# Second layer's modulation products: from TensorE matmuls to GpSimd multiply-and-add with a short TensorE sum

## The edit

For each of layer 1's twelve modulation units, GpSimd multiplies the eight 128 x 512 row blocks by a per-partition scalar (a column of `cstat`) and sums them in SBUF; for the four units whose context values are needed it does so for both vectors. TensorE then only sums over the 128 partitions, with `pick` (a column of ones) as weights: 8 matmuls for the first unit of a chunk, 4 for the second, against 32 for each before. The two sums of a chunk stand after the fourth hidden block and after the down product. The units come in another order (i and i + 6 in chunk i), VectorE's bias addition moves to the chunk's end, and `modu_used`, which frees the buffer for the next load, now comes from GpSimd when all of a unit is multiplied. The sums lie in buffers that are idle then.

```diff
@@ SP, in chunk(ip, p, more)
                     if more and v in (1, 5):
 
-                        u = 2 * i + v // 4
-                        sp.wait_ge(modu_used, u + 1)
+                        sp.wait_ge(modu_used, 2 * i + v // 4 + 1)
+                        u = i + (FC - 1) * (v // 4)
                         sp.dma_start(mod_unit, ...).then_inc(modu_in, 16)
@@ GpSimd
             pool.memset(facc, 0.0).then_inc(facc_zero, 1)
+            prods = adds = 0
+
+            def product(dst, k, v):
+                return pool.tensor_scalar(dst, mod_unit[:, k, :], cstat[:, k, v:v + 1], None, ALU.mult)
+
+            for u in range(2 * (FC - 1)):
+                nv = 2 if u % 2 == 0 and u // 2 < 4 else 1
+                pool.wait_ge(modu_in, 16 * (u + 1))
+                if u >= 2:
+                    pool.wait_ge(msum_used, u - 1)
+                for v in range(nv):
+                    product(msum[u % 2][:, v, :], 0, v).then_inc(msum_step, 1)
+                adds += nv
+                for x in range(nv, nv * KD):
+                    k, v = x // nv, x % nv
+                    if x >= nv + 2:
+                        pool.wait_ge(msum_step, adds - 1)
+                    product(mprod[:, x % 2, :], k, v).then_inc(mprod_ready, 1)
+                    prods += 1
+                    pool.wait_ge(mprod_ready, prods)
+                    pool.wait_ge(msum_step, adds - nv + 1)
+                    acc = msum[u % 2][:, v, :]
+                    pool.tensor_tensor(acc, acc, mprod[:, x % 2, :], ALU.add).then_inc(msum_step, 1)
+                    adds += 1
+                pool.wait_ge(msum_step, adds)
+                pool.sem_inc(modu_used, 1)
+                pool.sem_inc(msum_ready, 1)
@@ VectorE, in chunk(ip, p, more)
                 if more:
                     rest_weights(6, ip, p)
-                    dve.wait_ge(modu_used, 3 + 2 * i)
-                    nc.vector.tensor_tensor(modr[:, bass.ds(2 * i, 2), :], ...).then_inc(modu_added, 1)
                 add_down(0, range(T), i)
...
                 if more:
                     add_down(1, range(2 * T), i)
                     rest_weights(8, ip, p)
+                    dve.wait_ge(msum_used, 2 + 2 * i)
+                    nc.vector.tensor_tensor(modr[:, bass.ds(i, 2, FC - 1), :], ...).then_inc(modu_added, 1)
@@ TensorE
+            def mod_sums(second, i):
+                pe.wait_ge(msum_ready, second + 1 + 2 * i)
+                nv = 1 if second else 2
+                for v in range(nv):
+                    for j in range(4):
+                        last = nc.tensor.matmul(PS[32 * j:32 * j + 32, 6, second * P:second * P + P], pick[:, v, :],
+                                                msum[second][:, v, j * P:j * P + P], start=(v == 0), stop=(v == nv - 1),
+                                                tile_position=(0, 32 * j), skip_group_check=True)
+                last.then_inc(msum_used, 1)
@@ in chunk(ip, p, more)
-                    if more:                       # after each pair of hidden blocks
-                        pe.wait_ge(modu_in, 16 * (half + 1) + 32 * i)
-                        if half == 0:
-                            pe.wait_ge(modu_added, 1 + i)
-                        mod_products(PS[:, 6, half * P:half * P + P], mod_unit).then_inc(modu_used, 1)
+                if more:                           # after all four hidden blocks
+                    pe.wait_ge(modu_added, 1 + i)
+                    mod_sums(0, i)
                 for half in range(2):
                     ...                            # the down product
+                if more:
+                    mod_sums(1, i)
```

More of the change, by code:

```diff
@@ L204, in backbone @@
         qsum = sb("qsum", [P, 3, 4 * T])
+        assert nc.sbuf_base - rope_g_at >= 4 * 2 * N
+        msum = [modb[:, 0, :].rearrange("p (v n) -> p v n", v=2),
+                nc.alloc_sbuf_tensor_at("msum_b", [P, 2, N], F32, offset=rope_g_at)]
+        mprod = modb[:, 1, :].rearrange("p (b n) -> p b n", b=2)
+        pick = sb("pick", [P, 2, 32])
         aTl = AT_[:, 0:2048].rearrange("p (k n) -> p k n", k=KD)
@@ L268, in backbone @@
         modu_in, modu_used, modu_added = sem("modu_in"), sem("modu_used"), sem("modu_added")
+        pick_ready, mprod_ready, msum_step, msum_ready, msum_used = (sem(n) for n in (
+            "pick_ready", "mprod_ready", "msum_step", "msum_ready", "msum_used"))
         dve_step, act_step = sem("dve_step"), sem("act_step")
@@ L585, in _ @@
             pool.memset(cstat[:, :, :], 0.0).then_inc(zeroed, 1)
+            pool.memset(pick[:, :, :], 0.0).then_inc(pick_ready, 1)
+            pool.wait_ge(pick_ready, 1)
+            for v in range(2):
+                pool.memset(pick[:, v, v:v + 1], 1.0).then_inc(pick_ready, 1)
             pool.memset(ones[:, :], 1.0).then_inc(zeroed, 1)
@@ L1349, in chunk @@
                     rest_weights(6, ip, p)
-                    dve.wait_ge(modu_used, 3 + 2 * i)
-                    nc.vector.tensor_tensor(modr[:, bass.ds(2 * i, 2), :], PS[:, 6, 0:2 * P].rearrange("p (u n) -> p u n", u=2),
-                                            biasr[:, bass.ds(2 * i, 2), :], ALU.add).then_inc(modu_added, 1)
                 add_down(0, range(T), i)
@@ L1360, in chunk @@
                     rest_weights(8, ip, p)
+                    dve.wait_ge(msum_used, 2 + 2 * i)
+                    nc.vector.tensor_tensor(modr[:, bass.ds(i, 2, FC - 1), :], PS[:, 6, 0:2 * P].rearrange("p (u n) -> p u n", u=2),
+                                            biasr[:, bass.ds(i, 2, FC - 1), :], ALU.add).then_inc(modu_added, 1)
                 else:
@@ L1927, in hidden @@
                              lo_from=lo_from)
+            def mod_sums(second, i):
[7 more added lines that the diff above has]
+                last.then_inc(msum_used, 1)
+            pe.wait_ge(pick_ready, 3)
             def chunk(ip, p, more):
```

## The computation

```python
for i in range(DEPTH):                       # DEPTH = 2
    need_ctx = i < DEPTH - 1
    mod_l = silu_c @ w_mod[i] + b_mod[i]     # latent: all 6 parts used
    mod_c = silu_cc @ w_mod[i] + b_mod[i]    # context: layer 1 uses sh1, sc1 only
    sh1_l, sc1_l, g1_l, sh2_l, sc2_l, g2_l = jnp.split(mod_l[:, None, :], N_MOD, axis=-1)
    ...
    a_l = _modulate(_rms_norm(h_lat, norm1_g[i]), sh1_l, sc1_l)
    ...
    if i % 2 == 0:
        f = _swiglu(tokens, ffn_w_gate[k], ffn_w_up[k], ffn_w_down[k])   # layer 0
    else:
        f = _moe(tokens, moe_router[k], moe_w_gate[k], moe_w_up[k], moe_w_down[k])
```

## Baseline

| what | value |
|---|---|
| median of three runs | 2212.49 us |
| the profiled execution | 2214.53 us, its span 2212.5 us |
| TensorE matmuls busy over the span | 2085.5 us (94%) |
| VectorE, ScalarE, GpSimd busy | 1484.9, 1100.0 and 80.4 us |
| dense SwiGLU stage, 440 to 480 us | TensorE busy 40.00 of 40.00 us, granted clock 1.00; VectorE 20.28, ScalarE 7.50, GpSimd 0.00 us; DMA share 0.45 |
| loads of a modulation unit, 340 to 700 us | 2048 KB each, median 8.8 us from issue to landing |
| first modulation load of layer 1 | issued at 291.64 us |
| last dense chunk ends, GpSimd's first gating after it | 743.07 us |

### One profiled run, no edit

One profiled execution on the slowest core, in us unless ns is written; L12 is line 12 of the kernel. 1 busy time (PEld: TensorE's weight loads), 2 busy tenths in 40 slices (PEclk: granted clock), 3 DMA queues, 4 the chain that ended last, 5 costly groups with the idle time before them and its releaser, 6 DMA issues.

```text
span 2212.5 us, 28647 instructions
## 1 busy us (share of the span) xinstructions
PE 2085.5 (94%) x10800; PEld 1676.6 (76%) x10800; DVE 1484.9 (67%) x1369; ACT 1100.0 (50%) x1126; POOL 80.4 (4%) x51
## 2 busy tenths in 40 slices
PE   3999899999999899989888999999999999999996
PEld 3776688888888788857647878878787887878785
DVE  2574543444435576669637878888887878788886
ACT  3454332222222343422216767766767776777674
POOL 0001000000000100025200000000000000000000
PEclk7999999999999999999998999999999999999998
DMA  9253353434432113422046989999898999999893
GB/s 340 83 192 134 101 185 133 153 134 172 167 126 88 57 58 96 134 76 77 13 159 223 374 309 373 341 340 365 316 374 310 369 342 339 348 334 375 314 374 149
DMA packets 236140, 494.92 MB, mean 224 GB/s; under 512 B 10312, under 2 KB 51704, under 8 KB 236056
## 3 DMA queue, kind: packets, MB, share of 16 engines
q1 hardware_dynamic: 231928, 490.46, 62.0%
q0 software_dynamic: 896, 2.22, 0.3%
q10 hardware_dynamic: 3232, 1.03, 0.2%
HBM read 492.61 MB, written 1.06 MB: 223 GB/s over the span
## 4 chain that ended last, share of the span: by engine, by line
PE 64%; issue 24%; DVE 6%; ACT 3%; DMA 1%; SPq 1%; POOL 1%; ACTq 0%; DVEq 0%; PEldq 0%; POOLq 0%
PE PS L2178 13%; PE PS L2182 13%; PE PS L2181 13%; PE PS L1805 4%; PE PS L1807 4%; PE PS L1806 4%; PE PS L1745 3%; PE PS L2127 3%; ACT m_hi L985 2%; PE PS L2225 1%; PE PS L2172 1%; PE PS L1868 1%; DMA modb<-in_w_mod 1%; PE PS L2064 1%; PE PS L1758 1%
## 5 line engine op out<-in xcount | busy, mean ns | idle before, releaser
L1580 DVE TENSOR_TENSOR m_lo<-m_raw,m_hi 128x2048 fp32r<-128x2048 f32 x336 | 751.5, 2287 | 163.5 <-ACT m_hi L985 162.5
L985 ACT ACTIVATE m_hi<-m_raw 128x2048 fp32r<-128x2048 f32 x336 | 619.2, 1907 | 49.6 <-DMA m_raw<-in_moe_w_gate 38.3
L2178 PE MATMUL PS<-m_hi,xe_hi 128*128 128x512 f32 x896 | 354.5, 396 | 10.9 <-DVE m_lo L1580 6.9
L2182 PE MATMUL PS<-m_hi,xe_lo 128*128 128x512 f32 x896 | 349.6, 390 | 0.0
L2181 PE MATMUL PS<-m_lo,xe_hi 128*128 128x512 f32 x896 | 349.6, 390 | 0.0
L2178 PEld LDWEIGHTS PS<-m_hi,xe_hi 128*128 128x128 f32 x896 | 168.8, 188 | 50.3 <-DVE m_lo L1580 9.8
L2181 PEld LDWEIGHTS PS<-m_lo,xe_hi 128*128 128x128 f32 x896 | 168.8, 188 | 36.3 <-issue 1.9
L2182 PEld LDWEIGHTS PS<-m_hi,xe_lo 128*128 128x128 f32 x896 | 168.8, 188 | 35.4
L2178 PE MATMUL PS<-m_hi,hT_hi 128*128 128x512 f32 x448 | 179.2, 400 | 0.0
L1805 PE MATMUL PS<-a_hi,f_hi 128*128 128x512 f32 x448 | 175.4, 391 | 1.6 <-DVE a_lo L1292 1.5
L2182 PE MATMUL PS<-m_hi,hT_lo 128*128 128x512 f32 x448 | 174.9, 390 | 0.0
(11 more groups left out here) (296 smaller groups left out, 3206.9 us busy)
## 6 DMA issues: line engine op xcount, KB each, us to landing
m_raw<-in_moe_w_gate SPq DMA_DIRECT2D x112, 1024.0 KB, 5.2
m_raw<-in_moe_w_up SPq DMA_DIRECT2D x112, 1024.0 KB, 5.3
m_raw<-in_moe_w_down SPq DMA_DIRECT2D x112, 1024.0 KB, 4.9
slab<-in_w_mod SPq DMA_DIRECT2D x19, 2048.0 KB, 8.8
s_raw<-in_ssd_w_in SPq DMA_DIRECT2D x20, 1024.0 KB, 5.2
f_raw<-in_ffn_w_gate SPq DMA_DIRECT2D x14, 1024.0 KB, 5.0
f_raw<-in_ffn_w_up SPq DMA_DIRECT2D x14, 1024.0 KB, 5.0
f_raw<-in_ffn_w_down SPq DMA_DIRECT2D x14, 1024.0 KB, 4.9
```

What stands on the lines that cost most here:

```text
L985: nc.scalar.activation(m_hi[:, v % HS_, :], m_raw[:, v % RS, :], ACT.Copy).then_inc(moe_hi, 1)
L1580: nc.vector.tensor_tensor(m_lo[:, v % RS, :], m_raw[:, v % RS, :], m_hi[:, v % HS_, :].bitcast(F32), ALU.subtract)\
L2178: ins = nc.tensor.matmul(bank, hi, w_hi, start=start, stop=False)
L2182: return nc.tensor.matmul(bank, lo, w_hi, start=False, stop=stop)
```

## Timing with the edit

The edit cost 4.2% of the run time.

The changed kernel takes 2305.6 us, the median of four runs (2298.5 to 2308.54), against 2212.73 us for the kernel before: ratio 1.0418, 95% interval 1.0402 to 1.0434. It is slower by 93 us.

The account below looks back on a forecast made before the run. TensorE was taken to bound the dense stage: its work shrinks by some 16 us, GpSimd's 65 us cycle just fits TensorE's 66.3 us chunk, and 3 us is allowed for stalls, giving 2199 us, range 2191 to 2224.

Parts of the forecast that it names:

- TensorE bounds the dense stage, and its own work shrinks by some 16 us: Dense stage: TensorE busy 40.00 of 40.00 us; twelve units' 25 us become 8.5 us of sums, gaining 2.8 us a chunk.
- A product costs 0.7 us: GpSimd's multiplication of a 128x512 block, taken between 0.44 us for a memset and 1.3 us; 16.8 us a chunk.
- An addition costs about 1.3 us: GpSimd's addition of 128x512, half of 2.37 us for 128x1024 plus its fixed part; 27.3 us a chunk.
- Contention with VectorE: Slowing of GpSimd by VectorE: no term in the 65 us cycle; only 3 us was allowed, for small stalls.
- Two landings of 8.8 us in series, and short gaps: GpSimd's loop with one buffer: 17.6 us of loads a chunk, plus 3.2 us at 0.07 us between dependent instructions.
- Weight loads behind a delayed modulation load have over 10 us of slack: Load queue: weight loads queued behind a late modulation load were said to have over 10 us to spare.
- The strongest way to the other side: Product as dear as an addition: cycle 79 us, TensorE waits in four chunks, about 2240 us; slower in all 0.20.
- GpSimd fits in the lighter chunks: Last two chunks, with less GpSimd work: its loop was said to fit easily within TensorE's chunk of 66.3 us.

## Looking back

### Why the prediction was wrong

The change was forecast to bring the kernel to 2199 us, as TensorE would do 16 us less work and GpSimd would just keep up. It went from 2212.7 to 2305.6 us. The main cause of the outcome is that GpSimd's loop (load a unit, multiply and add, give the buffer back) takes about 93 us a chunk in the first four chunks, where the chunk took 69.5 us before the change, and TensorE has to wait for the sums: four chunks took 373.5 us instead of 278, and the two lighter ones gave 2.5 us back. With nearly all of GpSimd's arithmetic left out and all else kept, the kernel took 2194.2 us.

- **TensorE bounds the dense stage, and its own work shrinks by some 16 us: right.** With nearly all of GpSimd's arithmetic left out the stage ended 17.3 us earlier than in the kernel before, and a chunk took 66.9 us instead of 69.5 (forecast: 66.3 instead of 69.1).
- **A product costs 0.7 us: the step that failed.** It was guessed between a memset's rate (0.44 us) and an addition (1.3 us), on the ground that it reads one tensor only. It takes 1.57 us, more than an addition. For 24 products a chunk that is 37.6 us instead of 16.8, 20.8 of the 27.6 us by which the cycle was underrated. The upper bound was wrong as well: an instruction with a per-partition scalar is not bounded by one with two tensors. Written as a multiplication of two tensors, the column repeated along the row, the same product took 1.04 us and the kernel 2264.4 us.
- **An addition costs about 1.3 us: right.** It measured about 1.28 us undisturbed.
- **Contention with VectorE: left out of the sum, with only 3 us in the whole kernel allowed for small stalls.** GpSimd's instructions become 2 to 3.7 us long when VectorE forms a remainder (a weight minus its rounded copy, two SBUF tensors) at the same time. Per chunk the 24 products took 42.6 instead of 37.6 us, the 21 additions 31.7 instead of 26.9, together 9.8 us. With those remainders taken off VectorE the cycle was 83.8 us and the kernel took 2265.4 us, 40 us less and still far more than before the change. The Trainium skill, page "SBUF — State Buffer", section "Who interferes with whom", states that a VectorE instruction with two SBUF inputs contends with a GpSimd instruction that reads SBUF, and one with at most one SBUF input, outside the two-port modes, does not. The trace agrees: the remainder of the hidden values, formed from two SBUF tensors, went from a median of 692 ns before to 1035 ns after (the two lines below, before and after), while the addition of a PSUM bank to SBUF stayed at 686 ns.

```profile
L1311 DVE TENSOR_TENSOR h_lo<-slab,h_hi x28: 691/692/694, 287.0 to 730.1; 128x512 fp32r<-128x512 f32 x28
...
L1352 DVE TENSOR_TENSOR h_lo<-slab,h_hi x28: 691/1035/1791, 287.5 to 822.4; 128x512 fp32r<-128x512 f32 x28
```

- **Two landings of 8.8 us in series, and short gaps: right.** The waits for loads were 17.0 us a chunk against 17.6 forecast, the gaps 1.8 against 3.2 us.
- **Weight loads behind a delayed modulation load have over 10 us of slack: wrong, but it cost nothing here.** They came so late that TensorE waited 6.6 to 7.5 us within the down product of each of four chunks. When GpSimd issued the modulation loads itself, these waits fell from 30.4 to 4.0 us in all and the waits for the sums grew from 57.5 to 101.9 us; the kernel took 2318.2 us. So the two waits of TensorE in a chunk were two faces of one lateness.
- **The strongest way to the other side was named, but too small.** A product as dear as an addition gave a cycle of 79 us and 2240 us. Its own terms give more: 4 x (79.3 - 69.1) less 2 x 2.8 us is 35 us, or 2248 us. The true price and the contention make the cycle 92.5 us.
- **That GpSimd fits in the lighter chunks: true only in part.** With one conditioning vector in every chunk (16 products and 14 additions) the cycle was 70.4 us on average and the kernel took 2216.6 us, so the loop of a lighter chunk, too, is longer than the 66.9 us of TensorE and leaves nothing of the gain. In the changed kernel the two lighter chunks took 136.5 us, where TensorE alone would need 134.

The sum with measured lengths is 37.6 + 26.9 + 9.8 + 1.8 + 17.0 = 93.1 us, beside a cycle of 92.5 us.

### What to carry to other kernels

Before work goes to an idle engine, add up its whole loop per period, with the load that a single buffer puts in series, and take every instruction's price from a measured one of the same form; a bound from another form does not hold. Leave more than a few per cent of margin, because the idle engine can be slowed by another engine's traffic, here by 9.8 us in a cycle of 92.5. When TensorE waits in two places of a period, follow the chain back to the loop that closes on itself: here, taking away a wait outside this loop only moved the idle time.

### What the runs showed of the hardware

- On GpSimd, 128x512 float32 took 1.57 us to multiply by a per-partition scalar, 1.28 us to add two tensors, and 1.04 us to multiply by a column repeated along the row. The Trainium skill, "GPSIMD Engine Reference", section "Performance versus the Vector engine", gives 769 ns as measured for 512 elements in its best loop, and 2.6 cycles an element for two inputs, which take turns at the read port. Here the form with one tensor input took the longest of the three, 1.57 us.
- The stretching of GpSimd goes with VectorE's remainders and hardly with the amount of GpSimd's own work: 59 us in all with 240 instructions of GpSimd (403 us busy against 128 x 1.566 + 112 x 1.28 = 344), 59 us with 180, 68 us with 240 of which 128 were the shorter form of the product, and 71 us with 240 that never waited for a load. With 42 of VectorE's remainders taken away it was 5 us.
- The contention works in both directions, but unevenly: VectorE's remainder of 128x2048 had a median of 2291 ns before and 2308 ns after, with a mean of 2290 and 2495 and a longest of 3219 ns. With 415 us of GpSimd's work beside the kernel before and nobody waiting for it, the time rose by 0.1% (-0.01% to 0.21%).
